# Hybrid decoder block on eight cores: the state space's rotation tables by doubling on GpSimd, its matrices in other blocks

## What was changed

- The tables are no longer sines of angles. From cos and sin of the first rotation (copied from the powers on VectorE) GpSimd doubles: entries n+1 to n+m are entries 1 to m turned by entry n. Six levels run before its first rope, the level of 64 in two halves after the first two ropes, and one negated copy after the third. One partition half holds 16 groups, the other the other 16, and eight DMAs write the tables to DRAM, each half twice. ScalarE's sines, VectorE's angle passes and the input c_mrow are gone.
- One set of matrices takes two blocks, from block 9 to block 25, with a second buffer for KB. The kernel product on TensorE stands after the projection in its block, and the copies of the turned matrices on ScalarE right after the softmax.
- The projection of u takes two parts a block in 12 to 15 and one a block in 16 to 23; its transposes are in blocks 24 to 29.
- The loads of the second weight group and of wu start in blocks 6 and 7, the former behind the tables' writes; the first loads of matrices and tables for the state space end in block 28 and not in block 30.

```diff
...
@@ -257,11 +257,10 @@
 
         def sp_setup_in2(e):
             e.dma_start(out=s_cs[:], in_=s_c).then_inc(sg["s_bc_in"], 16)
-            e.dma_start(out=mrow[:], in_=c_mrow).then_inc(sg["s_bc_in"], 16)
             e.dma_start(out=s_ds[:], in_=s_d).then_inc(sg["s_bc_in"], 16)
             e.wait_ge(sg["s_zero"], 1)
             for k in range(4):
-                e.dma_start(out=kpad.rearrange("o g c n -> (o g c) n")[k * 128:(k + 1) * 128, 0:240], in_=KB[:, 0:240]).then_inc(sg["s_pad_out"], 16)
+                e.dma_start(out=kpad.rearrange("o g c n -> (o g c) n")[k * 128:(k + 1) * 128, 0:240], in_=KB[0][:, 0:240]).then_inc(sg["s_pad_out"], 16)
             for dst, src in ((ropec, c_ropec), (ropes, c_ropes)):
                 e.dma_start(out=rope_part(dst, 1, 2), in_=rope_part(src, 1, 2)).then_inc(sg["rope2_in"], 16)
 
@@ -300,8 +299,6 @@
             step(turns(tht[:], tht[:], w1[:]))
             step(e.tensor_tensor(out=v3(ANG), in0=jv, in1=bc_j(tht), op=ALU.mult))
             turns(ANG[:], ANG[:], KT[:]).then_inc(sg["s_ang"], 1)
-            step(e.tensor_scalar(out=w2[:], in0=tht[:], scalar1=float(L), scalar2=None, op0=ALU.mult))
-            step(turns(ph[:], w2[:], w1[:]))
             step(e.tensor_tensor(out=w1[:], in0=lr, in1=lr, op=ALU.mult))
             step(e.tensor_tensor(out=w2[:], in0=li, in1=li, op=ALU.mult))
             step(e.tensor_tensor(out=w1[:], in0=w1[:], in1=w2[:], op=ALU.add))
@@ -310,6 +307,12 @@
             dve_a(e, 0)
             dve_a_evac(e, 0)
             e.wait_ge(sg["s_func"], 3)
+            for half in range(2):
+                ps = slice(64 * half, 64 * half + 64)
+                gs = slice(16 * 32 + 16 * half, 16 * 32 + 16 * half + 16)
+                e.tensor_copy(out=rot[ps, 0:16], in_=PR[ps, gs]).then_inc(sg["s_rot"], 1)
+                e.tensor_copy(out=rot[ps, 16:32], in_=PI[ps, gs]).then_inc(sg["s_rot"], 1)
+            e.wait_ge(sg["s_rot"], 4)
             step(e.tensor_tensor(out=PR[:], in0=PR[:], in1=MAG[:], op=ALU.mult))
             step(e.tensor_tensor(out=PI[:], in0=PI[:], in1=MAG[:], op=ALU.mult))
             e.tensor_scalar(out=PRs[:], in0=PR[:], scalar1=SGN1, scalar2=None, op0=ALU.mult).then_inc(sg["s_powers"], 1)
@@ -344,36 +347,48 @@
             e.wait_ge(sg["s_powers"], 3)
 
 
-        def dve_table_step(e, ch, k):
-            gs = slice(ch * 16, ch * 16 + 16)
-            tv = tang[:].rearrange("p (g m) -> p g m", g=16)
-            if k == 0:
-                if ch == 0:
-                    e.wait_ge(sg["s_bc_in"], 48)
-                else:
-                    e.wait_ge(sg["s_tab_out"], 32 * ch)
-                e.tensor_tensor(out=tv, in0=ph[:, gs].unsqueeze(2).to_broadcast([128, 16, 128]),
-                                in1=mrow[:].unsqueeze(1).to_broadcast([128, 16, 128]), op=ALU.mult).then_inc(sg["s_tstep"], 1)
-            elif k == 1:
-                e.wait_ge(sg["s_tstep"], 3 * ch + 1)
-                e.tensor_scalar(out=tkk[:], in0=tang[:], scalar1=MAGIC, scalar2=-MAGIC, op0=ALU.add, op1=ALU.add).then_inc(sg["s_tstep"], 1)
-            else:
-                e.wait_ge(sg["s_tstep"], 3 * ch + 2)
-                e.tensor_tensor(out=tang[:], in0=tang[:], in1=tkk[:], op=ALU.subtract).then_inc(sg["s_tstep"], 1)
-
-        def act_tables(e, ch):
-            e.wait_ge(sg["s_tstep"], 3 * ch + 3)
-            e.activation(out=tkk[:], in_=tang[:], func=AF.Sin, scale=SGN2PI).then_inc(sg["s_tfunc"], 1)
-            e.wait_ge(sg["s_tfunc"], 3 * ch + 1)
-            e.activation(out=tang[:], in_=tang[:], func=AF.Abs).then_inc(sg["s_tfunc"], 1)
-            e.wait_ge(sg["s_tfunc"], 3 * ch + 2)
-            e.activation(out=tang[:], in_=tang[:], func=AF.Sin, scale=-6.2831845, bias=HALFPI).then_inc(sg["s_tfunc"], 1)
-
-        def sp_tables(e, ch):
-            e.wait_ge(sg["s_tfunc"], 3 * ch + 3)
-            e.dma_start(out=ssm_tab[0, :, ch * 2048:(ch + 1) * 2048], in_=tang[:]).then_inc(sg["s_tab_out"], 16)
-            e.dma_start(out=ssm_tab[1, :, ch * 2048:(ch + 1) * 2048], in_=tkk[:]).then_inc(sg["s_tab_out"], 16)
-
+        T4 = turn[:].rearrange("p (k g m) -> p k g m", k=2, g=16)
+        turned = [0]
+
+        def pool_turn_first(e):
+
+            e.memset(T4[:, 0, :, 0:1], 1.0).then_inc(sg["s_turn"], 1)
+            e.memset(T4[:, 1, :, 0:1], 0.0).then_inc(sg["s_turn"], 1)
+            e.wait_ge(sg["s_rot"], 4)
+            e.tensor_copy(out=T4[:, :, :, 1], in_=rot[:].rearrange("p (k g) -> p k g", k=2)).then_inc(sg["s_turn"], 1)
+            turned[0] = 3
+
+        def pool_turn_level(e, n, g0, g1):
+
+            m = min(n, 127 - n)
+            gs = slice(g0, g1)
+            ng = g1 - g0
+            src = T4[:, :, gs, 1:m + 1]
+            C4, S4 = (t[:, 0:2 * ng * m].rearrange("p (k g m) -> p k g m", k=2, g=ng) for t in (tC, tS))
+            cn, sn = (T4[:, k, gs, n:n + 1].unsqueeze(1).to_broadcast([128, 2, ng, m]) for k in range(2))
+            e.wait_ge(sg["s_turn"], turned[0])
+            e.tensor_tensor(out=C4, in0=src, in1=cn, op=ALU.mult).then_inc(sg["s_turn"], 1)
+            e.tensor_tensor(out=S4, in0=src, in1=sn, op=ALU.mult).then_inc(sg["s_turn"], 1)
+            e.wait_ge(sg["s_turn"], turned[0] + 2)
+            e.tensor_tensor(out=T4[:, 0, gs, n + 1:n + 1 + m], in0=C4[:, 0], in1=S4[:, 1], op=ALU.subtract).then_inc(sg["s_turn"], 1)
+            e.tensor_tensor(out=T4[:, 1, gs, n + 1:n + 1 + m], in0=C4[:, 1], in1=S4[:, 0], op=ALU.add).then_inc(sg["s_turn"], 1)
+            turned[0] += 4
+
+        def pool_turn_neg(e):
+
+            e.wait_ge(sg["s_turn"], turned[0])
+            e.tensor_scalar(out=turn_neg[:], in0=turn[:, 2048:4096], scalar1=-1.0, scalar2=None, op0=ALU.mult).then_inc(sg["s_turn"], 1)
+            turned[0] += 1
+
+        TURNS = 3 + 4 * 8 + 1
+
+        def sp_tables(e):
+            e.wait_ge(sg["s_turn"], TURNS)
+            for src in range(2):
+                ps, cs = slice(64 * src, 64 * src + 64), slice(2048 * src, 2048 * src + 2048)
+                for dst, cos, sin in ((slice(0, 64), turn[ps, 0:2048], turn[ps, 2048:4096]), (slice(64, 128), turn[ps, 0:2048], turn_neg[ps, :])):
+                    e.dma_start(out=ssm_tab[0, dst, cs], in_=cos).then_inc(sg["s_tab_out"], 16)
+                    e.dma_start(out=ssm_tab[1, dst, cs], in_=sin).then_inc(sg["s_tab_out"], 16)
 
         def dve_q_step(e, o, k):
             q4 = tq[:].rearrange("p (g s c) -> p g s c", g=4, s=L)
@@ -396,7 +411,8 @@
             if k == 0:
                 if o == 0:
                     e.wait_ge(sg["s_powers"], 3)
-                    e.wait_ge(sg["s_bc_in"], 48)
+                    e.wait_ge(sg["s_bc_in"], 32)
+                    e.wait_ge(sg["s_turn"], TURNS)
                 else:
                     e.wait_ge(sg["s_k"], o)
                     e.wait_ge(sg["s_m3"], o)
@@ -438,22 +454,22 @@
 
         def act_mats_k(e, o):
             e.wait_ge(sg["s_e"], o + 1)
-            if o >= 1:
-                e.wait_ge(sg["s_kpad_out"], 64 * o)
+            if o >= 2:
+                e.wait_ge(sg["s_kpad_out"], 64 * (o - 1))
             e.activation(out=MOb[o % 2][:].rearrange("p (g n) -> p g n", g=4),
                          in_=E[:].rearrange("p (g n) -> p g n", g=4)[:, :, 16:272], func=AF.Copy).then_inc(sg["s_m3"], 1)
             e.wait_ge(sg["s_k"], o + 1)
             if o == 0:
                 e.wait_ge(sg["s_pad_out"], 64)
-            e.activation(out=KB[:, 16:256], in_=banks[6][:, 16:256], func=AF.Copy).then_inc(sg["s_kact"], 1)
+            e.activation(out=KB[o % 2][:, 16:256], in_=banks[6][:, 16:256], func=AF.Copy).then_inc(sg["s_kact"], 1)
 
         def dve_mats_k(e, o):
             e.wait_ge(sg["s_kact"], o + 1)
             if o == 0:
-                e.wait_ge(sg["s_bc_in"], 48)
-            else:
-                e.wait_ge(sg["s_kpad_out"], 64 * o)
-            e.tensor_tensor(out=KB[:, 0:16], in0=banks[6][:, 0:16], in1=s_ds[:, o * 16:(o + 1) * 16], op=ALU.add).then_inc(sg["s_kdve"], 1)
+                e.wait_ge(sg["s_bc_in"], 32)
+            elif o >= 2:
+                e.wait_ge(sg["s_kpad_out"], 64 * (o - 1))
+            e.tensor_tensor(out=KB[o % 2][:, 0:16], in0=banks[6][:, 0:16], in1=s_ds[:, o * 16:(o + 1) * 16], op=ALU.add).then_inc(sg["s_kdve"], 1)
 
         def sp_mats_out(e, o):
             e.wait_ge(sg["s_m01"], o + 1)
...
@@ -480,20 +496,17 @@
                             in_=kpad[o, :, :, (t0 + s_) * 16:(t0 + s_) * 16 + n].rearrange("g c n -> c g n")).then_inc(sg["s_toep_out"], 16)
 
 
-        SETUP = tuple(range(2, 26, 3))
+        SETUP = tuple(range(9, 25, 2))
         Q_AT, E_AT = {}, {}
         for o_, s_ in enumerate(SETUP):
             for k_ in range(3):
-                Q_AT.setdefault(s_ + k_, []).append((o_, k_))
-                E_AT.setdefault(s_ + 1 + (k_ == 2), []).append((o_, k_))
-        TURN_AT = {s_ + 3: o_ for o_, s_ in enumerate(SETUP)}
-        K_AT = {s_ + 4: o_ for o_, s_ in enumerate(SETUP)}
```

(70 more changed lines are left out.)

## The program it belongs to

```python
def s5_branch(u, a_re, a_im, log_dt, b_re, b_im, c_re, c_im, d_skip, w_glu):
    # u: (B, S, 512) -> 32 groups of 16 channels, a 64-dim complex state per group
    lr, li = a_re, a_im
    dt = exp(log_dt)[:, None]
    mag = exp(lr * dt)
    ab_re, ab_im = mag * cos(li * dt), mag * sin(li * dt)
    den = lr * lr + li * li
    nr, ni = ab_re - 1.0, ab_im
    f_re = (nr * lr + ni * li) / den
    f_im = (ni * lr - nr * li) / den
    bb_re = f_re[..., None] * br - f_im[..., None] * bi
    bb_im = f_re[..., None] * bi + f_im[..., None] * br
    bu_re, bu_im = einsum(u, bb_re), einsum(u, bb_im)
    xr, xi = associative_scan(x[t] = a * x[t-1] + bu[t])      # complex
    y = einsum(xr, c_re) - einsum(xi, c_im) + d_skip * u
    z = gelu(y) @ w_glu
    return z[..., :1024] * sigmoid(z[..., 1024:])

h = rmsnorm(x); proj = h @ w_in            # q, k, v, u, gates
o_g, lse_g = dilated_group_attention(...)  # windows 128, 512, 2048, dilations 1, 4, 16
attn = sum(softmax(lse) * o_g)
merged = gate0 * (attn @ w_attn_out) + gate1 * s5_branch(u, ...)
x = x + merged @ w_out
x = x + (silu(h2 @ w_gate) * (h2 @ w_up)) @ w_down; out = rmsnorm(x)
```

## Baseline

| what | value |
| --- | --- |
| median of 3 runs | 2160.02 us (2117.48 to 2304.89) |
| the profiled execution: time, span | 2118.69 us, 2117.2 us |
| its cores | 2106.1 to 2117.2 us, granted clock 0.972 to 0.977 |
| TensorE, VectorE, ScalarE, GpSimd busy | 92%, 45%, 41%, 17% |
| 60 to 120 us: TensorE, VectorE busy | 49.01, 56.74 us of 60 |
| 200 to 300 us: TensorE busy, granted clock | 73.48 us of 100, 0.88 |
| 300 to 400 us: TensorE busy, granted clock | 77.84 us of 100, 0.91 |
| 1400 us to the end: TensorE busy | 709.95 us of 717 |
| ScalarE L366, a load of the sine table | 1283 ns, twice |
| VectorE L355, L359, L362, the angle passes | 2497, 2136, 2285 ns, twice each |
| VectorE L384, L386, L391, one set of matrices | 1377, 1248, 1867 ns |

### Its profile

How to read it: one execution, slowest core, us unless ns; L and a number is a source line. 1 busy time by engine, 2 the same in 40 slices (tenths; PEclk the granted TensorE clock), 3 DMA queues, 4 the chain that set the end, 5 groups by cost and what they waited for, 6 DMA issues and landing times.

```text
span 2117.2 us, 36803 instructions; the slowest of 8 cores (2106.1 to 2117.2 us)
## 1 busy us (share of the span) xinstructions
PE 1952.2 (92%) x11624; PEld 1025.0 (48%) x11624; DVE 954.6 (45%) x1986; ACT 872.6 (41%) x1720; POOL 355.3 (17%) x645
## 2 busy tenths in 40 slices
PE   3888668799999999879999999999999999999998
PEld 1555446544444666654444444444444444444443
DVE  4984747645555547864455323232323232232312
ACT  3756537725544655773233232231323232323211
POOL 1655635400001235650000200000000000000000
PEclk9999879799999999989999999999999999999999
DMA  6624367662333333585244795021212212130301
GB/s 165 164 72 129 98 187 213 158 126 104 120 130 103 98 88 92 171 179 120 80 123 121 148 198 146 15 87 50 80 60 60 80 43 98 31 110 21 100 1 60
DMA packets 116859, 223.86 MB, mean 106 GB/s; under 512 B 49216, under 2 KB 73024, under 8 KB 112576
## 3 DMA queue, kind: packets, MB, share of 16 engines
q1 hardware_dynamic: 107392, 174.84, 26.0%
q0 software_dynamic: 9280, 46.66, 12.9%
HBM read 205.48 MB, written 57.39 MB: 124 GB/s over the span
## 4 chain that ended last, share of the span: by engine, by line
PE 78%; DVE 6%; DMA 5%; issue 5%; ACT 4%; SPq 2%; POOL 1%; DVEq 0%; ACTq 0%; POOLq 0%
PE bank L1651 14%; PE bank L1658 14%; PE bank L1688 14%; PE bank L1354 5%; PE bank L1359 5%; PE bank L813 4%; PE bank L1408 4%; PE bank L1384 2%; PE bank L1379 2%; PE bank L617 2%; PE bank L821 2%; DMA wg<-wqkv 1%; PE bank L1372 1%; DMA tab<-ssm_tab 1%; SPq L479 1%
## 5 line engine op out<-in xcount | busy, mean ns | idle before, releaser
L1651 PE MATMUL bank<-h2fm,wgu 128*128 128x512 bf16 x1408 | 332.6, 379 | 0.0
L1658 PE MATMUL bank<-h2fm,wgu 128*128 128x512 bf16 x1408 | 332.6, 379 | 0.0
L1629 DVE TENSOR_TENSOR actb<-silu,bank 128x512 bf16<-128x512 f32 x176 | 121.1, 688 | 425.0 <-PE bank L1658 410.9
L1688 PE MATMUL bank<-wd,actb 128*128 128x512 bf16 x1342 | 290.9, 379 | 0.5 <-DVE xr L1609 0.5
L1593 ACT ACTIVATE silu<-bank 128x512 f32<-128x512 f32 x176 | 105.1, 597 | 405.5 <-PE bank L1651 405.3
L1651 PEld LDWEIGHTS bank<-h2fm,wgu 128*128 128x128 bf16 x1408 | 137.7, 98 | 166.2
L1658 PEld LDWEIGHTS bank<-h2fm,wgu 128*128 128x128 bf16 x1408 | 137.8, 98 | 166.1
L1688 PEld LDWEIGHTS bank<-wd,actb 128*128 128x128 bf16 x1342 | 131.3, 98 | 159.0 <-issue 1.0
L813 PE MATMUL bank<-wg,h_fm 128*128 128x512 bf16 x768 | 192.6, 396 | 14.2 <-DMA wg<-wqkv 12.2
L967 ACT ACTIVATE prob<-bank,ob 128x256 bf16<-128x256 f32 (+1 forms) x384 | 136.5, 427 | 111.2 <-DVE ob L1059 86.5
L1519 ACT ACTIVATE junkf<-xr 128x1024 bf16<-128x1024 f32 x32 | 33.8, 1057 | 250.9 <-DVE xr L1609 250.9
(11 more groups left out here) (194 smaller groups left out, 2784.9 us busy)
## 6 DMA issues: line engine op xcount, KB each, us to landing
xst<-x SPq DMA_DIRECT2D x32, 512.0 KB, 6.4
xres<-x SPq DMA_DIRECT2D x32, 512.0 KB, 5.4
x1buf<-xres SPq DMA_DIRECT2D x32, 512.0 KB, 4.0
xf<-x1buf SPq DMA_DIRECT2D x32, 512.0 KB, 4.3
xr<-x1buf SPq DMA_DIRECT2D x32, 512.0 KB, 3.7
out<-xr SPq DMA_DIRECT2D x32, 512.0 KB, 2.9
maty<-ssm_mats SPq DMA_DIRECT2D x16, 896.0 KB, 6.3
dpw<-wdp POOLq DMA_DIRECT2D x8, 1664.0 KB, 14.6
```

The source lines that it names most:

```text
L1629: e.tensor_tensor(out=AC3[:, c, :], in0=silu[m % 2][:], in1=banks[2 + m % 2][:, :], op=ALU.mult).then_inc(sg["f_act"], 1)
L1651: ins = e.matmul(banks[m % 2][:, :], lhsT=W[:, kc, cs], rhs=H2[:, kc, :], start=kc == 0, stop=kc == 7)
L1658: ins = e.matmul(banks[2 + m % 2][:, :], lhsT=W[:, 8 + kc, cs], rhs=H2[:, kc, :], start=kc == 0, stop=kc == 7)
L1688: ins = e.matmul(bF[k % 3][:, :], lhsT=AC3[:, c, i * 128:(i + 1) * 128], rhs=WDF[c][:, half * 512:(half + 1) * 512], start=c == 0, stop=c ...
```

## Measured

Change in run time: +1.2%.

| what | before | after |
| --- | --- | --- |
| ratio of the times, with its 95% interval | 1 | 1.0122 (1.0104 to 1.0139) |
| the profiled execution's time and span | 2118.69 us, 2117.2 us | 2144.8 us, 2143.3 us |
| spans of the cores | 2106.1 to 2117.2 us | 2128.2 to 2143.3 us |
| VectorE, ScalarE, GpSimd busy | 954.6, 872.6, 355.3 us | 942.9, 855.9, 385.9 us |
| end of the first sequence's ropes (start of the last) | 395.17 us | 419.85 us |

The change made the kernel 1.2% slower, about 26 us. VectorE and ScalarE have less work, as meant. The last row says where the time went: 24.7 of the 26 us are there when the first sequence's blocks end.

The account below looks back on a forecast made before the run. In the first sequence's 48 attention blocks TensorE was held not to be the limit, idling while VectorE, ScalarE and SyncE's queue do setup. Savings of 31 us and costs of 10 gave 2118 - 31 + 10 = 2097 us, range 2073 to 2125.

Parts of the forecast that it names:

- The sines leave the path: First sequence's blocks: TensorE no longer waits behind ScalarE's two groups of sines, about 8.5 us each; about 13 us saved.
- The matrices leave blocks 2 to 8: Two and a third matrices leave nearly always busy VectorE there, moving to blocks 9 to 24; about 10 us saved.
- The tables can be loaded some blocks ahead: First state-space product: TensorE's 10.7 us wait for late tables goes, as they load earlier; about 8 us saved.
- The doubling: GpSimd at the start: six small levels about 17 us, rope 3 to 6 us late; 3 us lost.
- The table writes: At the start: 4 MB of tables written beside the loads of x; 2 us lost.
- SyncE's queue: A matrix every second block: about 17 us of issues against 15 us for two blocks; 5 us lost.
- strongest rival: Queue paces blocks 11 to 25, state loads late, slowed doubling holds up first blocks; 2135 us, no chance of its own.

## Afterwards

### Why the prediction was wrong

It forecast 2097 us, 1% faster; the kernel became 1.2% slower (ratio 1.0122, 1.0104 to 1.0139; 2144.8 us against 2118.7 in the profiled executions). The main cause is SyncE's DMA queue (SyncE issues the DMAs of its queue one after another, in the order of the program), in two places. In the first, the Toeplitz pieces of the state-space matrices, 16 small writes a set that take about 10.5 us to issue, came every second block instead of every third. The queue was then never idle for an engine, each pair of blocks took 18.9 us (between the ropes of blocks 19 and 34 a pair took 15.2 us before), and the loads of the attention state stood in line behind the pieces: VectorE waited 49.9 us for them where it had waited 5.1. In the second, eight table writes of 512 KB stood on the queue ahead of the first store of the attention output, and VectorE waited 13.3 us for that store. With the 16 pieces replaced by one write of the same bytes the changed kernel took 2104.9 us, and the old one with the same replacement 2106.7 us (ratios to the old kernel 0.9912 and 0.9919): without the full queue nothing of the loss is left. That the pieces cost by their time of issue, and not by the DMA engines' work, is argued from the traces (DMA engines 35% busy in that stretch) and was not run by itself.

How late a block is, is read from its rope, a step of GpSimd that runs once a block, three blocks ahead, against the same rope of the old kernel.

- **The sines leave the path: right, a little too large.** Forecast 13 us. The first group gave 7.9 us: the rope of block 18 was 11.3 us late, that of block 19 only 3.4. The second showed 4.0 us (15.3 late before it, 11.4 behind it), in a stretch that the queue paced.
- **The matrices leave blocks 2 to 8: right.** Forecast 10 us, 7.9 us between the ropes of blocks 7 and 11; with the matrices put back into their old blocks the lateness there grew from 15.0 to 16.7 us instead.
- **The tables can be loaded some blocks ahead: the number about right, the mechanism not.** Forecast 8 us; 11.5 us came back between the ropes of blocks 34 and 35. But the first load of tables was issued at 317.02 us, later than before (302.68), behind the last set's pieces; VectorE's wait for it was hidden because the blocks before it were later still. That is luck. With the matrices and loads in their old blocks and the tables written early, VectorE waited 12.3 us for them, as before (13.0). With the pieces of the old kernel replaced by one write, and its sines kept, it waited 3.6. The queue ahead of the load made the wait, not the making of the tables.
- **The doubling: too small.** Forecast 17 us of GpSimd, a first rope 3 to 6 us late, and 3 us of loss. It began at 17.30 us and ended at 39.14 us, where the first rope began, 7.2 us later than before; the ropes of blocks 5 and 6 were 5.5 and 6.8 us late, so about twice the forecast stayed.
- **The table writes: the first step that failed.** Forecast 2 us, from bytes beside the loads of x. They cost 9.6 us at once (between the ropes of blocks 6 and 7) and more later; spread over four blocks, two each, behind the block's own store, they gave back 21 us (ratio 1.0024, 1.0010 to 1.0037). The prediction looked at which loads share the bandwidth and not at what is next in line on the same in-order queue, and whose buffer that frees.
- **SyncE's queue: the step that decides.** The prediction had the 15 us a set, put two blocks' worth of issues at 17 us beside 15 us of block time, and took 5 us for the difference. Measured: 18.9 us a pair, and 31 us lost between the ropes of blocks 19 and 34. With the matrices in their old blocks 22 us came back (ratio 1.0019, 1.0005 to 1.0034). Three things were mis-sized. The 5 us don't follow from the prediction's own numbers: 2 us too long in each of the seven pairs from the first set to the last is 14 us. A queue without a pause has no slack left for the waits that it has anyway: 7.9 us in the stretch, most of it until the small writes that the pieces read from had landed. And the blocks there could run faster than assumed: with the pieces replaced by one write, the ropes of blocks 19 to 34 took 13.7 us a pair, so the queue held back the very gains in the list above. The prediction named this mechanism as its strongest rival, at 2135 us, and still ended its range at 2125 us, although its sum of issues already exceeded its time of two blocks.
- **The two places are not simply added.** Of the 26 us, the matrices put back alone gave back 22, and the table writes spread alone 21. A stretch that a full queue paces has a fixed length, so what delays its start delays its end. With both undone two runs took 2110.2 and 2115.5 us, against 2121.6 to 2126.8 us in five runs of the kernel before on that chip: what is left of the change seems to pay about 10 us when the queue is left alone. That figure has no interval.
- **The projection of u over more blocks** was given no price. With its old blocks the ratio was 1.0082 (1.0062 to 1.0102): no gain in it, and 3 to 8 us of the loss, with a cause that stays open.

By "DMA: Bandwidth & Descriptors" of the Trainium skill, section "Rules for kernel authors", many small transfers should be coalesced, as under 64 KB one pays mostly overhead. The trace agrees: 16 writes of 16 and 32 KB take 10.51 us of issue, one of 384 KB takes 0.33 us. The section "Issuing engines are not separate DMA queues" of the same page of the Trainium skill says that using several issuing engines only saves the time of the sequencer, "which is usually small relative to the DMA itself". In this trace a piece took about 0.65 us to issue and 2.1 to 2.2 us (median) from issue to landing, so its issue was indeed the smaller part. But the pieces' transfers overlap and their issues do not: by the traces the issues, and not the DMA engines, which were busy 35%, were the limit of a stretch of 124 us.

### What to carry to other kernels

Budget the issuing queue like an engine: add up its issues over one period of the loop, and if the sum comes near the period's time, expect the queue to pace it and everything that the queue serves to be late. When a DMA moves in program order, look at the next instruction on the same queue and at the buffer that it frees, not only at the bytes. And when a stretch is paced by a full resource, a delay ahead of it is carried to its end (with the table writes spread, the first set went out 20.2 us earlier and the last rope started 19.6 us earlier), so the terms of a forecast can't be judged one by one.

### What the runs showed of the hardware

- The issue of a DMA on SyncE's queue is 0.33 us for a block's 132 KB store, about 0.65 us each in the run of 16 small pieces, and about 2.3 us each for 512 KB writes from the third of eight on. The same 132 KB store took 2.52 us right behind these eight. Issue time is thus not only a matter of the instruction; it grows with what went out just before.
- GpSimd's one-input multiply by a constant over 2,048 elements took 5.36 us, in all six traces that have it, while its two-input products of 1,024 elements took 1.95 us: 2.6 ns an element against 1.9. The simpler operation was not the cheaper one for each element.
- GpSimd's product of 256 elements took 0.66 us, and the next of the same size 1.65 us, beginning at 23.88 us, while VectorE scaled a norm (L537, from 23.41 us, 1.59 us instead of 1.28). It goes both ways: VectorE's next product of 512 elements took 1.16 us, and 0.69 us before, when GpSimd was idle there. The two were not separated by a run of their own, so that the one slows the other is read from the timelines only.

```profile
23.25 0.66 POOL L370 TENSOR_TENSOR tC<-turn 128x256 f32<-128x256 f32 x1
23.88 1.65 POOL L371 TENSOR_TENSOR tS<-turn 128x256 f32<-128x256 f32 x1
...
34.59 1.96 POOL L371 TENSOR_TENSOR tS<-turn 128x1024 f32<-128x1024 f32 x1
...
60.22 5.36 POOL L380 TENSOR_SCALAR turn_neg<-turn 128x2048 f32<-128x2048 f32 x1
```
